# Two of the four token sums and their low parts on GpSimd, and the first part's down tiles of the last feed-forward added by VectorE with the factor ALPHA

### What is the reference?

```python
def _swiglu(x, w_gate, w_up, w_down):
    return (jax.nn.silu(x @ w_gate) * (x @ w_up)) @ w_down

def _layer(x, ...):
    x = _layer_norm(ALPHA * x + 0.5 * _swiglu(x, ffn1_gate, ffn1_up, ffn1_down), ln1_g, ln1_b)
    ...   # convolution and sparse attention, then attention into the memory, each with a norm
    x = _layer_norm(ALPHA * x + 0.5 * _swiglu(x, ffn2_gate, ffn2_up, ffn2_down), ln4_g, ln4_b)
```

### What was edited?

The sums T3 and T4 and their low parts move from VectorE to GpSimd, both sums at the place where VectorE makes T1 and T2; for the first feed-forward ScalarE also scales the two sums in place. ScalarE's scaling of `Y` by ALPHA in the second feed-forward goes; the first part's eight down tiles are added by VectorE from PSUM, with the factor ALPHA, in place of ScalarE's copy and GpSimd's add.

```diff
@@ fold_strands, back
-    ffn[RING].mid.append(("fold sums", which, 0))
-    ffn[RING].end.append(("fold sums", which, 1))
+    ffn[RING].mid.append(("fold sums", which))
...
             fold_strands(ffn, g, 2)
-            for k in range(KD // 2):
-                ffn[2 * RING + k].end.append(("scale", k))
+def scaled_late(pr):
+    return pr.which == 2 and folded(2, pr.g) and pr.part == 0
+
+def added_by(which, g, downs):
+    return ADDED_AT[which, g.index] + (max(0, downs - KD) if which == 2 and folded(2, g) else downs)
@@ tensor, fold
-                        pe.wait_ge(fold_lo, 4 * stage_of(two) + fresh + 1)
+                        pe.wait_ge((fold_lo, fold_late_lo)[fresh // 2], 2 * stage_of(two) + fresh % 2 + 1)
@@ scalar
                 elif kind == "fold part":
...
-                    act.activation(TH[:, k, :, 0:w], TF[:, k, :, 0:w], ACT.Copy, scale=1.0 / ALPHA if which == 1 else 1.0)\
-                        .then_inc(fold_hi, 1)
+                    act.wait_ge((fold_summed, fold_late)[k // 2], 2 * FOLDED.index((which, current[0].index)) + k % 2 + 1)
+                    last = act.activation(TH[:, k, :, 0:w], TF[:, k, :, 0:w], ACT.Copy, scale=1.0 / ALPHA if which == 1 else 1.0)
+                    if which == 1 and k >= 2:
+                        last = act.activation(TF[:, k, :, 0:w], TF[:, k, :, 0:w], ACT.Copy, scale=1.0 / ALPHA)
+                    last.then_inc(fold_hi, 1)
-                elif kind == "scale":
...
-                            act.activation(Y[:, j, 0:g.cols], Y[:, j, 0:g.cols], ACT.Copy, scale=ALPHA)
...
+                elif pr.half is None and scaled_late(pr):
+                    pass
                 elif pr.half is None:
...
                     evac(pr, FG[:, pr.j % 2, cols(pr)]).then_inc(product_read[pr.slot], 1)
@@ vector
-                dve.tensor_tensor(t[2], b22, b12, ALU.subtract).then_inc(fold_summed, 1)
-                dve.wait_ge(fold_summed, k0 + 2)
-                dve.tensor_tensor(t[3], b21, t[1], ALU.subtract).then_inc(fold_summed, 1)
...
-                elif kind == "fold part":
+                elif kind == "fold part" and what[1] < 2:
                     fold_low(*what)
...
+                elif pr.kind == "down" and pr.half is None and scaled_late(pr):
+                    y = Y[:, pr.j, cols(pr)]
+                    dve.wait_ge(product, pr.p + 1)
+                    dve.scalar_tensor_tensor(y, y, ALPHA, in_psum(pr), ALU.mult, ALU.add).then_inc(product_read[pr.slot], 1)
@@ gpsimd
+            def fold_tokens(which):
...
+                pool.tensor_tensor(TF[:, 2, :, 0:w], Y[:, 4:8, w:2 * w], Y[:, 0:4, w:2 * w], ALU.subtract).then_inc(fold_late, 1)
+                pool.wait_ge(fold_summed, k0 + 2)
+                pool.tensor_tensor(TF[:, 3, :, 0:w], Y[:, 4:8, 0:w], TF[:, 1, :, 0:w], ALU.subtract).then_inc(fold_late, 1)
+
+            def fold_low(which, k):
...
+                pool.wait_ge(fold_late, k0 + k - 1)
+                pool.wait_ge(fold_hi, 2 * k0 + k + 1)
+                low, full, high = TL[:, k, :, 0:w], TF[:, k, :, 0:w], TH[:, k, :, 0:w].bitcast(F32)
+                pool.tensor_tensor(low, full, high, ALU.subtract).then_inc(fold_late_lo, 1)
...
+                elif kind == "fold sums":
+                    fold_tokens(*what)
+                elif kind == "fold part" and what[1] >= 2:
+                    fold_low(*what)
...
-                elif pr.kind == "down" and pr.half is None:
+                elif pr.kind == "down" and pr.half is None and not scaled_late(pr):
```

More of the change, by code:

```diff
@@ L791, in encoder_step @@
         fold_summed, fold_hi, fold_lo = sem("fold_summed"), sem("fold_hi"), sem("fold_lo")
+        fold_late, fold_late_lo = sem("fold_late"), sem("fold_late_lo")
         keep_moved = sem("keep_moved")
@@ L1811, in take_up @@
                     w, k, which = current[0].cols // 2, what[1], what[0]
-                    act.wait_ge(fold_summed, 4 * FOLDED.index((which, current[0].index)) + k + 1)
-                    act.activation(TH[:, k, :, 0:w], TF[:, k, :, 0:w], ACT.Copy, scale=1.0 / ALPHA if which == 1 else 1.0)\
-                        .then_inc(fold_hi, 1)
+                    act.wait_ge((fold_summed, fold_late)[k // 2], 2 * FOLDED.index((which, current[0].index)) + k % 2 + 1)
[3 more added lines that the diff above has]
+                    last.then_inc(fold_hi, 1)
                 elif kind == "restore":
@@ L1852, in consume_ffn @@
             def consume_ffn(pr):
-                base = ADDED_AT[pr.which, pr.g.index]
                 if pr.kind == "gate":
                     if pr.part:
-                        act.wait_ge(added, base + KD * pr.part)
+                        act.wait_ge(added, added_by(pr.which, pr.g, KD * pr.part))
                     evac(pr, FG[:, 0, cols(pr)], ACT.Silu).then_inc(product_read[pr.slot], 1)
@@ L1864, in consume_ffn @@
                     act.activation(HH[:, pr.f, cols(pr)], FP_[:, cols(pr)], ACT.Copy).then_inc(hidden_hi, 1)
+                elif pr.half is None and scaled_late(pr):
+                    pass
                 elif pr.half is None:
-                    a = base + KD * pr.part + pr.j
+                    a = added_by(pr.which, pr.g, KD * pr.part + pr.j)
                     if a >= 2:
@@ L2138, in fold @@
                 if two.part:
-                    dve.wait_ge(added, ADDED_AT[two.which, two.g.index] + KD * two.part)
+                    dve.wait_ge(added, added_by(two.which, two.g, KD * two.part))
                 if isinstance(two.before[0], Pair):
@@ L2159, in fold @@
                         sum_low(following, i)
-            def fold_tokens(which, second):
+            def fold_tokens(which):
                 g = current[0]
-                w, k0 = g.cols // 2, 4 * FOLDED.index((which, g.index))
+                w, k0 = g.cols // 2, 2 * FOLDED.index((which, g.index))
                 if which == 1:
@@ L2170, in fold_tokens @@
                         dve.wait_ge(x_hi[h], KD * (3 + 2 * g.index + 1))
[L2171 to L2178, removed]
-                dve.tensor_tensor(t[2], b22, b12, ALU.subtract).then_inc(fold_summed, 1)
-                dve.wait_ge(fold_summed, k0 + 2)
-                dve.tensor_tensor(t[3], b21, t[1], ALU.subtract).then_inc(fold_summed, 1)
+                dve.tensor_tensor(TF[:, 0, :, 0:w], Y[:, 0:4, w:2 * w], Y[:, 0:4, 0:w], ALU.subtract).then_inc(fold_summed, 1)
+                dve.wait_ge(fold_summed, k0 + 1)
+                dve.tensor_tensor(TF[:, 1, :, 0:w], Y[:, 4:8, w:2 * w], TF[:, 0, :, 0:w], ALU.subtract)\
+                    .then_inc(fold_summed, 1)
             def fold_low(which, k):
                 g = current[0]
-                w, k0 = g.cols // 2, 4 * FOLDED.index((which, g.index))
-                dve.wait_ge(fold_summed, k0 + (2, 4, 3, 4)[k])
-                dve.wait_ge(fold_hi, k0 + k + 1)
+                w, k0 = g.cols // 2, 2 * FOLDED.index((which, g.index))
+                dve.wait_ge(fold_summed, k0 + 2)
+                if k == 1:
+                    dve.wait_ge(fold_late, k0 + 2)
+                dve.wait_ge(fold_hi, 2 * k0 + k + 1)
                 low, full, high = TL[:, k, :, 0:w], TF[:, k, :, 0:w], TH[:, k, :, 0:w].bitcast(F32)
@@ L2496, in consume @@
                     if pr.j == 0:
-                        dve.wait_ge(added, ADDED_AT[pr.which, pr.g.index] + 2 * KD)
+                        dve.wait_ge(added, added_by(pr.which, pr.g, 2 * KD))
                     dve.wait_ge(product, pr.p + 1)
@@ L2702, in norm_step, with fold_tokens @@
                                        ALU.subtract).then_inc(x_lo[h], 1)
+            def fold_tokens(which):
+                g = current[0]
+                w, k0 = g.cols // 2, 2 * FOLDED.index((which, g.index))
+                if which == 1:
+                    pool.wait_ge(residual, MEM_AT + len(g.tiles))
+                    pool.wait_ge(keep_moved, HELD)
+                else:
+                    for h in range(2):
+                        pool.wait_ge(x_hi[h], KD * (3 + 2 * g.index + 1))
+                pool.tensor_tensor(TF[:, 2, :, 0:w], Y[:, 4:8, w:2 * w], Y[:, 0:4, w:2 * w], ALU.subtract).then_inc(fold_late, 1)
+                pool.wait_ge(fold_summed, k0 + 2)
+                pool.tensor_tensor(TF[:, 3, :, 0:w], Y[:, 4:8, 0:w], TF[:, 1, :, 0:w], ALU.subtract).then_inc(fold_late, 1)
+            def fold_low(which, k):
+                g = current[0]
+                w, k0 = g.cols // 2, 2 * FOLDED.index((which, g.index))
+                pool.wait_ge(fold_late, k0 + k - 1)
+                pool.wait_ge(fold_hi, 2 * k0 + k + 1)
+                low, full, high = TL[:, k, :, 0:w], TF[:, k, :, 0:w], TH[:, k, :, 0:w].bitcast(F32)
+                pool.tensor_tensor(low, full, high, ALU.subtract).then_inc(fold_late_lo, 1)
             def take_up(strand):
```

### What does the profiler show before the change?

How to read it: one execution, slowest core, us unless ns; L and a number is a source line. 1 busy time by engine, 2 the same in 40 slices (tenths; PEclk the granted TensorE clock), 3 DMA queues, 4 the chain that set the end, 5 groups by cost and what they waited for, 6 DMA issues and landing times.

```text
span 2498.3 us, 40575 instructions
## 1 busy us (share of the span) xinstructions
PE 2403.2 (96%) x15879; PEld 2175.5 (87%) x15879; DVE 1236.4 (49%) x2223; ACT 1080.1 (43%) x2025; POOL 1299.6 (52%) x860
## 2 busy tenths in 40 slices
PE   8999999999999999998999999999989999999998
PEld 8888889888999999987789888888659899899998
DVE  1000002366757566287452689997263436565433
ACT  4333333444545443445543533323463535545341
POOL 4777665543546465422252676766403426556463
PEclk9999999999999999999999999999899999999999
DMA  4444532454233332533121234333502212343322
GB/s 144 122 120 115 162 97 78 137 161 146 79 108 93 93 115 82 156 118 128 34 79 40 69 101 102 110 101 89 171 11 77 60 43 77 112 140 89 116 85 70
DMA packets 427685, 251.85 MB, mean 101 GB/s; under 512 B 23232, under 2 KB 415552, under 8 KB 426224
## 3 DMA queue, kind: packets, MB, share of 16 engines
q1 hardware_dynamic: 389712, 197.88, 27.7%
q10 hardware_dynamic: 35216, 39.38, 4.9%
q0 software_dynamic: 2576, 12.07, 1.3%
HBM read 222.20 MB, written 25.15 MB: 99 GB/s over the span
## 4 chain that ended last, share of the span: by engine, by line
PE 81%; ACT 5%; DVE 5%; POOL 4%; issue 2%; DMA 1%; ACTq 0%; DVEq 0%; POOLq 0%
PE LIN L1052 59%; PE LIN L972 14%; POOL WL L2618 2%; PE TR L1397 1%; PE LIN L1129 1%; ACT WH L1449 1%; POOL XL L2701 1%; PE TR L1105 1%; PE LIN L1345 1%; ACT PR L1995 1%; ACT PT L2020 1%; PE TR L1206 1%; PE TR L1384 1%; DVE SC L2213 1%; DVE PR L2557 1%
## 5 line engine op out<-in xcount | busy, mean ns | idle before, releaser
L2618 POOL TENSOR_TENSOR WL<-WRAW,WH 128x1024 fp32r<-128x1024 f32 (+2 forms) x306 | 715.7, 2344 | 424.6 <-ACT WH L1449 420.5
L1052 PE MATMUL LIN<-XH,WH 128*128 128x256 f32 (+4 forms) x1880 | 601.9, 336 | 21.1 <-DVE Y L2295 6.4
L1052 PE MATMUL LIN<-XL,WH 128*128 128x256 f32 (+4 forms) x1880 | 595.1, 332 | 0.0
L1052 PE MATMUL LIN<-XH,WL 128*128 128x256 f32 (+4 forms) x1880 | 594.6, 332 | 0.0
L1052 PE MATMUL LIN<-HH,WH 128*128 128x256 f32 (+2 forms) x1632 | 465.0, 307 | 1.3 <-POOL HL L2644 0.7
L1052 PE MATMUL LIN<-HL,WH 128*128 128x256 f32 (+2 forms) x1632 | 462.2, 305 | 0.0
L1052 PE MATMUL LIN<-HH,WL 128*128 128x256 f32 (+2 forms) x1632 | 461.4, 305 | 0.0
L1052 PEld LDWEIGHTS LIN<-XH,WH 128*128 128x128 f32 (+1 forms) x1880 | 346.6, 190 | 61.6 <-issue 18.4
L1449 ACT ACTIVATE WH<-WRAW 128x1024 fp32r<-128x1024 f32 (+1 forms) x310 | 318.2, 1028 | 155.6 <-DMA WRAW<-in_ffn_down 52.8
L1052 PEld LDWEIGHTS LIN<-XL,WH 128*128 128x128 f32 (+1 forms) x1880 | 345.8, 189 | 34.1
L1052 PEld LDWEIGHTS LIN<-XH,WL 128*128 128x128 f32 (+1 forms) x1880 | 344.8, 189 | 33.8
(11 more groups left out here) (259 smaller groups left out, 4048.7 us busy)
## 6 DMA issues: line engine op xcount, KB each, us to landing
WRAW<-in_ffn_gate SPq DMA_DIRECT2D x70, 512.0 KB, 3.8
WRAW<-in_ffn_up SPq DMA_DIRECT2D x70, 512.0 KB, 3.8
WRAW<-in_ffn_down SPq DMA_DIRECT2D x64, 512.0 KB, 3.7
WRAW<-in_w_mix_in SPq DMA_DIRECT2D x44, 512.0 KB, 3.8
WRAW<-in_ffn_down SPq DMA_DIRECT2D x32, 384.0 KB, 3.4
WRAW<-in_w_mix_out SPq DMA_DIRECT2D x16, 512.0 KB, 3.7
WRAW<-in_w_mem_q SPq DMA_DIRECT2D x16, 512.0 KB, 3.8
WRAW<-in_w_mem_o SPq DMA_DIRECT2D x16, 512.0 KB, 3.7
```

What stands on the lines that cost most here:

```text
L1052: last = pe.matmul(LIN[0:pr.rows, pr.slot, out:out + w], wt[:, SLOT[pr.tile], c, 0:pr.rows], x[:, c, col:col + w], start=(c == 0 and wt is ...
L2618: pool.tensor_tensor(WL[:, SLOT[n], 0:nk, 0:width], raw(n)[:, 0:nk, 0:width], WH[:, SLOT[n], 0:nk, 0:width].bitcast(F32), ALU.subtract).th ...
```

### What were the times without the change?

| | |
|---|---|
| time, median of 3 runs | 2498.18 us (2497.47 to 2498.34) |
| the profiled execution | 2500.18 us, span 2498.3 us, granted TensorE clock 0.989 |
| TensorE matmul (PE) | 2403.2 us busy, 96% |
| GpSimd (POOL) | 1299.6 us busy, 52% |
| VectorE (DVE) | 1236.4 us busy, 49% |
| ScalarE (ACT) | 1080.1 us busy, 43% |
| chain that ended last | PE 81%, ACT 5%, DVE 5%, POOL 4% |

### What was predicted before the run?

The prediction took GpSimd to bound the stretch where the change acts, ahead of a 96% busy TensorE. It summed 7 + 4 - 2 = 9 us later at most, took 8, and forecast 2506 us, 8 in 10 between 2499 and 2514.

### Did it help?

About level: a run takes 0.46% more time than it did.

The changed kernel takes 2509.55 us (median of 6 runs, 2507.18 to 2510.3) against 2498.01 us before (6 runs): 1.0046 times as long, 95% interval 1.0033 to 1.0059, so 11.5 us slower.

What follows compares the result with a forecast made beforehand.

Steps and rivals of the forecast that it cites:

- GpSimd bounds the stretch: Second feed-forward's first pair: ScalarE's copy PA is late after waiting 2.54 us for GpSimd's FP; the change gives GpSimd more.
- The other way that the prediction named: GpSimd's sums fit its idle time, lighter VectorE and ScalarE streams shorten the 3.0 us wait: about 2495 us; faster 0.07.
- 2.7 us for a sum or low part on GpSimd: Each moved operation of 1088 elements a row takes GpSimd 2.7 us, 11 us for four; VectorE needs 1.3 us each.
- The copy PA, and TensorE with it, 7 us later in the second feed-forward: Second feed-forward: GpSimd's added work ahead of the FPs makes ScalarE's copy PA, and TensorE, 7 us later.
- 4 us in the first feed-forward: First feed-forward: GpSimd has more idle time, but ScalarE gets two passes of 1.1 us ahead of PA; 4 us lost.
- Some of the delay falls into idle time, so 8 rather than 9 us: Whole kernel: 9 us later at most; some of GpSimd's delay may fall into idle time, so 8 us taken.
- The dropped scaling gives 2 us back: ScalarE's scaling, about 5 us in all, goes; TensorE felt about 0.6 us per pair, so 2 us are gained.
- The down tiles gain nothing: Down tiles: ScalarE's and GpSimd's work is off TensorE's path, VectorE's adds should fit between products; no gain.
- slow each other a little: VectorE's T1 took 1.93 instead of 1.29 us beside GpSimd's low parts; mutual slowing makes T4 later still.

### Why was the prediction right?

It forecast 2506 us, between 2499 and 2514, and the time is 2509.55 us, 11.5 us above the kernel before. The direction, the place and the mechanism were right; the size was 3.5 us short, and that it came so near is in part luck, as the points below show. A stage is here the stretch from ScalarE's first copy of a gate tile of the second half (FG, 288 columns) to its last copy of a pair's half product (PA) in the first part of the feed-forward.

The main cause: GpSimd got three operations of 2.5 us or more (T3, T4 and the first low part) into a stretch that had lasted some 13 us, in which it also makes the products of gate and up (FP), for which ScalarE waits in order, and TensorE for ScalarE's PSUM copies; the fourth, the last low part, comes behind them. In the second feed-forward ScalarE's wait for the first FP grew from 0.94 to 6.12 us and for the last from 2.54 to 3.38 us, and TensorE's waits in the stage from 5.1 to 7.3 us although 1.9 us of the old waits had gone. With this move alone the kernel took 2508.6 us, ratio 1.0045, against 1.0046 for the whole change.

Point by point:

- *GpSimd bounds the stretch.* Right. With the same operations put behind the FPs in GpSimd's order the kernel took 2503.48 us, a ratio of 1.0022 instead of 1.0046. What stayed shows that the load counts beside the order: T3 and T4 then delayed the last FP, for which ScalarE waited 5.12 us. The other way that the prediction named, a wait shortened by a lighter VectorE, had something to it: the last FP itself ran in 0.79 us instead of 1.84. But it now stood behind a low part of 2.50 us.
- *2.7 us for a sum or low part on GpSimd.* Right: 2.5 us undisturbed, against 1.29 us on VectorE. The Trainium skill gives GpSimd about half of VectorE's speed for two-input arithmetic ("GPSIMD Engine Reference", 3. Performance versus the Vector engine); the trace agrees, 2.5 by 1.29 is 1.9.
- *The copy PA, and TensorE with it, 7 us later in the second feed-forward.* Right in size. Counted from the first FG copy of the second half, PA came 19.2 us later instead of 13.2, and the third copy of the pair 22.8 instead of 15.4. But it wasn't all PA: TensorE stopped earlier, 4.6 us for the FG copy of the gate tile, and 2.7 us for PA. And it wasn't all waiting: against the kernel that has the rest of the change without this move (47.5 us) the stage grew by 7.2 us, of which 4.1 us are waits (3.2 to 7.3) and about 2.9 us half clock, which the estimate didn't have. That it came to 7 is partly luck.
- *4 us in the first feed-forward.* This is the term that was mis-sized: its stage grew by 6.8 us, from 51.9 to 58.7. PA itself came 4.4 us later (22.1 instead of 17.7 us after the first FG copy), as estimated, but TensorE waited 5.6 us more and ran 26 instead of 12 matmuls at half speed, 1.4 us. ScalarE's two passes, reckoned at 2.2 us, cost 2.9 with the clock: without them the stage took 55.8 us. What the estimate left too small was the low part ahead of the last FP: with the low parts back on VectorE as well, the stage took 53.1 us, 2.7 us less again.
- *Half clock.* No term of the sum had it. With the longer waits 14 more matmuls in the first and 31 more in the second stage ran at 1.2 GHz, at about 0.10 us each 1.4 and 3.1 us.
- *Some of the delay falls into idle time, so 8 rather than 9 us.* Not borne out: the two stages grew by 11.7 us and the kernel by 11.5 us, more than the full 9.
- *The dropped scaling gives 2 us back.* Right: with the down tiles and the scaling changed alone the stage fell from 49.8 to 47.5 us; with the scaling and the old down tiles put back in the changed kernel, it took 57.1 us instead of 54.7. The kernel with the down tiles and the scaling alone took 2493.48 us, a ratio of 0.9987 (0.9977 to 0.9997); of its 4 us some 2 lie outside this stage and stay unexplained.
- *The down tiles gain nothing.* Right: 333.3 us from the pairs to the end before, 333.2 us after, though VectorE took the adds at 0.72 us each in place of ScalarE's copy and GpSimd's 1.36 us.

With the sums alone on GpSimd the kernel took 2502.38 us (1.0021), with the low parts alone 2501.86 us (1.0018): each half costs, the sums in the second feed-forward, the low parts in both, with ScalarE's passes in the first. How much of the loss came from GpSimd and VectorE running side by side wasn't measured by a kernel of its own. An estimate from the rows of the second feed-forward: T3 took 3.58 us, the wait for T2 1.23 and T4 2.93; two undisturbed operations of 2.5 us would have ended 2.7 us earlier, of the 4.8 us by which the first FP stood behind its inputs.

### What carries over to other kernels?

Before work is moved to an engine that is on average half idle, list what this engine does in the very stretch, and who waits for it in order: GpSimd was busy 52% of the span, and four operations of 2.5 us, twice in the kernel, cost 11 us of 2498; three of each four stood ahead of products that the next engine waits for. Two-input operations that VectorE and GpSimd should do side by side are to be counted one after the other where a trace shows them taking turns, as here (4.86 us for three that VectorE alone does in 3.9). A wait of several us on a nearly saturated TensorE can bring matmuls at half clock behind it, and no fixed charge fits: in the first stage of two of the kernels waits of 5.9 and 6.4 us went with 2 and 38 of them.

### What did the runs show of the hardware?

VectorE and GpSimd didn't slow each other a little: they took turns. VectorE's and then GpSimd's timeline after, in the first feed-forward:

```profile
611.23 1.29 DVE L2169 TENSOR_TENSOR TF<-Y 128x1088 f32<-128x1088 f32 x1 [0.29 <-issue]
612.56 3.53 DVE L2171 TENSOR_TENSOR TF<-Y,TF 128x1088 f32<-128x1088 f32 x1
```

```profile
611.45 3.49 POOL L2712 TENSOR_TENSOR TF<-Y 128x1088 f32<-128x1088 f32 x1
616.17 2.93 POOL L2714 TENSOR_TENSOR TF<-Y,TF 128x1088 f32<-128x1088 f32 x1 [1.22 <-DVE TF L2171]
```

T1 runs at its full speed, 611.23 to 612.52. T3 starts during it and ends at 614.94, which is T1's end and then 2.42 us, about its undisturbed 2.5 us. T2 starts at 612.56 and ends at 616.09, T3's end and then 1.15 us. The three take 4.86 us for 1.29 + 2.5 + 1.29 = 5.1 us of work, where VectorE alone needs 3.9 us for three such sums: nothing was gained by giving T3 to the other engine. The Trainium skill has a rule for this ("SBUF — State Buffer", Who interferes with whom): a VectorE instruction with two inputs in SBUF contends with a GpSimd instruction that reads SBUF, for ports under an exclusive lock. The trace agrees. The low parts behind them, run while VectorE was mostly quiet, kept their 2.5 us.

Half clock also followed short waits: in the kernel before, with no wait over 1.8 us in the first feed-forward's start, the granted clock was 0.83 from 620 to 630 us, where TensorE was busy 7.56 of 10 us. And a longer wait could leave the clock alone: in the second feed-forward before, TensorE waited 3.0 us without a break, and the granted clock of 2125 to 2135 us was 1.00.
